# Output-projection banks moved into the attention tail, a new cross-attention order, and 32-row biases

## The diff under test

- `wo` banks 0 and 1 are computed inside the last two rounds of the attention, bank 4 before the last sums of squares; the other `wo` banks, the `h1T` transposes and the first two `mq` heads are interleaved, and `mq` 0 and 1 go by halves of the contraction.
- The steps of the cross-attention have another order on PE, DVE and ACT, and an Exp of a dummy value stands ahead of the first softmax, the Sqrt one at its end.
- The down bias no longer starts y in expert 0 but in expert 1 (`y_start`), from a 128-row layout, one 32-row tile for each bank.
- The gate and up biases take 32 rows instead of 128, and after each expert's down product both biases of the next expert are written. `b_gate_up` and `b_down` are laid out anew on the host.
- The router uses one bank for each token tile.

```diff
-CROSS = [("mq", 0), ("mq", 1), ("cS", 0), ("mq", 2), ("cS", 1), ("mq", 3), ("cS", 2), ("cT", 0), ("cS", 3), ("cT", 1),
-         ("cPV", 0), ("cT", 2), ("out", 0), ("cPV", 1), ("cT", 3), ("out", 1), ("cPV", 2), ("cPV", 3), ("out", 2)]
+CROSS = [("mq", 0), ("mq", 1), ("cS", 0), ("mq", 2), ("cS", 1), ("cT", 0), ("cS", 2), ("mq", 3), ("cPV", 0), ("cT", 1),
+         ("cS", 3), ("cT", 2), ("cPV", 1), ("out", 0), ("cPV", 2), ("cT", 3), ("out", 1), ("cPV", 3), ("out", 2)]
...
+        if q == HEADS + 1:
+            order.append(("wo", 1))
...
+        if q == HEADS:
+            order.append(("wo", 0))
...
-    stage("wo", 6)
-    stage("h1T", 2)
-    order.extend([("wo", 6), ("wo", 7), ("h1T", 2), ("h1T", 3)])
+    order.extend([("wo", 4), ("wo", 2), ("wo", 3), ("h1T", 0), ("wo", 5), ("h1T", 1), ("wo", 6), ("wo", 7), ("h1T", 2),
+                  ("h1T", 3)])
...
-    stage("router", 1)
+    stage("router", 2)
...
-        gatesT = work[0:E, 5888:5888 + S]
+        gatesT = work[:, 5888:5888 + P]
+        gates_twice = v3(route, TT, 9 * TT * E, 2 * TT * E)
...
-        chosen = aug[:, :].rearrange("p (b q s) -> p b q s", b=2, q=4)
+        chosen = aug[:, 0:2 * SEATS].rearrange("p (b s) -> p b s", b=2)
         bgu = work[:, 0:512]
-        bdown = work[0:E, 512:512 + D]
+        bdown = work[:, 6144:6656]
 
 
         filled = [sem(f"filled{i}") for i in range(BANKS)]
...
@@ -425,8 +430,9 @@
             wait_filled(sp, "cPV", MEM_HEADS - 1)
             load_gate(1, 1, 1)
             wait_filled(sp, "mo", 3)
-            load("b_down", bdown, dram("b_down", "o e n -> (o e) n"))
             load_down(1, 0)
+            sp.wait_ge(sumsq["h2"], 4)
+            load("b_down", bdown, A["b_down"])
 
             def refill(used, count, load_piece, *where):
                 sp.wait_ge(used, count)
...
 
+            def wo_part(i, cs, b):
+
+                t, grp, n = i // 4, i // 2 % 2, i % 2
+                for c in cs:
+                    mm = nc.tensor.matmul(b[:, :], oT_v[:, 4 * grp + c, t * P:(t + 1) * P],
+                                          w_o[:, 4 * grp + c, n * 512:(n + 1) * 512], start=(c == 0), stop=(c == 3))
+                return mm
+
+            def wo_bank(i):
+
+                wo_part(i, range(4), wait_bank(pe, "wo", i)).then_inc(fill_sem("wo", i), 1)
+
             for q in range(HEADS + 2):
+                if q == HEADS + 1:
+                    wo_bank(1)
                 if q < HEADS:
                     if q == HEADS // 2:
                         for j in range(4):
...
                     product("memkv", n, parts)
+                if q == HEADS:
+                    pe.wait_ge(loaded["w_o"], 16)
+                    for i in range(4):
+                        wait_drained(pe, "PV", i)
+                    wo_bank(0)
                 if 1 <= q <= HEADS:
                     turn(2 * q - 1)
                 if q == HEADS:
...
                         nc.tensor.matmul(o, l, r, start=first, stop=stop)
+            wo_bank(4)
             pe.wait_ge(squares_ready, 5)
             wait_drained(pe, "PV", HEADS - 1)
             product("oss", 0, square_sums(ss, (4, 7), 2))
 
-            pe.wait_ge(loaded["w_o"], 16)
-            for i in range(8):
-                t, grp, n = i // 4, i // 2 % 2, i % 2
-                b = wait_bank(pe, "wo", i)
-                product("wo", i, contract(b[:, :], [oT_v[:, 4 * grp + c, t * P:(t + 1) * P] for c in range(4)],
-                                          [w_o[:, 4 * grp + c, n * 512:(n + 1) * 512] for c in range(4)]))
-
-                if i in (5, 7):
-                    t = (i - 5) // 2
-                    for j in (4 * t + 2, 4 * t + 3):
-                        wait_drained(pe, "wo", j)
-                    tile_to_T("h1T", h_v, t)
+            def h1T_part(i):
+
+                t, k = i // 2, i % 2
+                transposes("h1T", i, [(P * c, P, h_v[:, t, (4 * k + c) * P:(4 * k + c + 1) * P]) for c in range(4)])
+
+            wo_bank(2)
+            wo_bank(3)
+            wait_drained(pe, "wo", 2)
+            h1T_part(0)
+            wo_bank(5)
+            wait_drained(pe, "wo", 3)
+            h1T_part(1)
+            wo_bank(6)
+            b = wait_bank(pe, "wo", 7)
+            wo_part(7, range(2), b)
+            wait_drained(pe, "wo", 6)
+            h1T_part(2)
+            wo_part(7, range(2, 4), b).then_inc(fill_sem("wo", 7), 1)
+
+            def mq_part(j, cs, b):
+
+                for c in cs:
+                    mm = nc.tensor.matmul(b[:, 0:S], w_mq[:, c, j * P:(j + 1) * P], aT_v[:, c, :],
+                                          start=(c == 0), stop=(c == DC - 1))
+                return mm
+
+            pe.wait_ge(loaded["w_mq"], 16)
+            b_mq = [wait_bank(pe, "mq", j) for j in range(2)]
+            for t in range(TT):
+                wait_drained(pe, "h1T", 2 * t)
+            mq_part(0, range(3), b_mq[0])
+            wait_drained(pe, "wo", 7)
+            h1T_part(3)
+            mq_part(0, range(3, 4), b_mq[0])
+            mq_part(1, range(4), b_mq[1])
+            for t in range(TT):
+                wait_drained(pe, "h1T", 2 * t + 1)
+            for j in range(2):
+                mq_part(j, range(4, 8), b_mq[j]).then_inc(fill_sem("mq", j), 1)
 
             def out_part(j, i):
...
@@ -718,17 +771,9 @@
                 return nc.tensor.matmul(b[:, :], moT[:, j, t * P:(t + 1) * P], w_mo[:, j, n * 512:(n + 1) * 512],
                                         start=(j == 0), stop=(j == MEM_HEADS - 1))
 
-            pe.wait_ge(loaded["w_mq"], 16)
-            for name, j in CROSS:
+            for name, j in CROSS[2:]:
                 if name == "mq":
-                    b = wait_bank(pe, "mq", j)
-                    for c in range(DC):
-                        if j == 0 and c % 4 == 0:
-                            for t in range(TT):
-                                wait_drained(pe, "h1T", 2 * t + c // 4)
-                        mm = nc.tensor.matmul(b[:, 0:S], w_mq[:, c, j * P:(j + 1) * P], aT_v[:, c, :],
-                                              start=(c == 0), stop=(c == DC - 1))
-                    mm.then_inc(fill_sem("mq", j), 1)
+                    mq_part(j, range(DC), wait_bank(pe, "mq", j)).then_inc(fill_sem("mq", j), 1)
                 elif name == "cS":
                     wait_drained(pe, "mq", j)
...
@@ -832,9 +877,18 @@
             def bias(u, p, b, start=True):
 
                 for n in range(2):
-                    mm = nc.tensor.matmul(b[64 * n:64 * n + 64, :], chosen[:, p, 2 * u + n, :], bgu,
+                    r = slice(32 * (2 * u + n), 32 * (2 * u + n) + 32)
+                    mm = nc.tensor.matmul(b[64 * n:64 * n + 64, :], chosen[r, p, :], bgu[r, :],
                                           start=start, stop=False, skip_group_check=True)
                 return mm
+
+            def both_biases(p):
+
+                for n in range(2):
+                    for u, b in enumerate((bank[A_BANK], bank[B_BANK])):
+                        r = slice(32 * (2 * u + n), 32 * (2 * u + n) + 32)
+                        nc.tensor.matmul(b[64 * n:64 * n + 64, :], chosen[r, p, :], bgu[r, :],
+                                         start=True, stop=False, skip_group_check=True)
 
             def half_rows(b, lhsT, w, arrived, count, used, full, first=True):
 
...
+                    mm = nc.tensor.matmul(bank_d[2 * E * t:2 * E * t + 2 * E, S:S + P], gates_twice[:, t, :], ident, start=True, stop=True)
                 mm.then_inc(gatesT_full, 1)
 
-            def y_start(t):
-
-
-                if t == 0:
-                    pe.wait_ge(loaded["b_down"], 16)
-                for n in range(2):
-                    wait_role(3 + 2 * t + n)
-                    nc.tensor.matmul(bank[Y_BANK[2 * t + n]][:, :], gatesT[:, t * P:(t + 1) * P],
-                                     bdown[0:E, n * 512:(n + 1) * 512], start=True, stop=False, skip_group_check=True)
+            def y_start():
+
+
+                pe.wait_ge(gatesT_ready, 1)
+                pe.wait_ge(loaded["b_down"], 16)
+                for i in range(4):
+                    wait_role(3 + i)
+                for i in range(4):
+                    nc.tensor.matmul(bank[Y_BANK[i]][:, :], gatesT[E * i:E * i + E, :], bdown[E * i:E * i + E, :],
+                                     start=True, stop=False, skip_group_check=True)
 
             def add_residual(t):
 
...
@@ -922,10 +975,13 @@
                 else:
                     projection(p, bank_a, w_gate[p], gate_loaded[p], (by_pair, by_pair), gate_used, gate_full)
                     pe.wait_ge(res_ready, g)
+                if second:
+                    y_start()
                 if p == 1 and not last:
                     for t in range(TT):
                         scatter(0, t)
-                bias(1, p, bank_b)
+                if first:
+                    bias(1, p, bank_b)
...
@@ -960,10 +1016,12 @@
```

(169 more changed lines are left out.)

## What the kernel has to compute

```python
mixed = concat([rmsnorm(o_fox, g_fox_out), rmsnorm(o_mla, g_mla_out)])
h = h + mixed @ w_o
h = h + memory_cross_attention(rmsnorm(h, g_mem_q), rmsnorm(mem, g_mem_kv), w_mem_q, w_mem_kv, w_mem_o)
# moe_ffn on t = rmsnorm(h, g_ffn)
logits = t @ w_router + b_router
gates = softmax over the top 4 of 32, placed by one_hot
for e in range(32):
    gu = t @ w_gate_up[e] + b_gate_up[e]
    gate, up = min(gu[:, :1024], 7), clip(gu[:, 1024:], -7, 7)
    act = gate * sigmoid(1.702 * gate) * (up + 1)
    y = y + gates[:, e:e+1] * (act @ w_down[e] + b_down[e])
out = rmsnorm(h + y, g_final)
```

## Baseline

| | |
|---|---|
| time, median of 3 (lowest to highest) | 1146.34 us (1143.9 to 1148.7) |
| the profiled execution's own time | 1144.19 us |
| its span in the trace | 1142.4 us |
| PE busy | 1103.2 us (97%) |
| DVE busy | 243.4 us (21%) |
| ACT busy | 167.9 us (15%) |
| HBM read over the span | 432.66 MB, 380 GB/s |
| chain that ended last | PE 68%, DMA 27%, DVE 2% |
| bias matmuls (line 835) | 66.6 us busy, 256 of them |

### One profiled run, no edit

One profiled execution on the slowest core, in us unless ns is written; L12 is line 12 of the kernel. 1 busy time (PEld: TensorE's weight loads), 2 busy tenths in 40 slices (PEclk: granted clock), 3 DMA queues, 4 the chain that ended last, 5 costly groups with the idle time before them and its releaser, 6 DMA issues.

```text
span 1142.4 us, 13313 instructions
## 1 busy us (share of the span) xinstructions
PE 1103.2 (97%) x5270; PEld 482.7 (42%) x5270; DVE 243.4 (21%) x643; ACT 167.9 (15%) x349; POOL 4.1 (0%) x11
## 2 busy tenths in 40 slices
PE   9999998999999999999999998999999999999997
PEld 5878747634343434343434242434333334242432
DVE  1337523311111111112112121212121212111112
ACT  1315504210110101010101010101010101010102
POOL 0000100000000000000000000000000000000000
PEclk9999999989999999999999999999999999999999
DMA  9455238489999999999999999999999999999996
GB/s 368 175 241 238 77 154 359 161 315 429 427 427 430 429 428 429 430 427 429 429 427 429 429 428 428 429 428 429 429 430 427 430 429 427 429 429 428 429 426 258
DMA packets 33030, 434.01 MB, mean 380 GB/s; under 512 B 3921, under 2 KB 4305, under 8 KB 6897
## 3 DMA queue, kind: packets, MB, share of 16 engines
q1 hardware_dynamic: 32432, 431.63, 89.6%
q10 hardware_dynamic: 576, 2.10, 0.5%
HBM read 432.66 MB, written 1.05 MB: 380 GB/s over the span
## 4 chain that ended last, share of the span: by engine, by line
PE 68%; DMA 27%; DVE 2%; issue 1%; SPq 1%; ACT 1%; DVEq 0%; POOL 0%; ACTq 0%; POOLq 0%
PE bank L846 38%; DMA slots<-in_w_gate_up 18%; PE bank L520 9%; DMA slots<-in_w_down 9%; PE bank L835 3%; PE bank L827 3%; PE bank L859 3%; PE bank L554 2%; PE bank L543 1%; PE bank L509 1%; PE bank L729 1%; PE bank L718 1%; PE bank L949 1%; DVE work L1375 1%; DVE work L1374 1%
## 5 line engine op out<-in xcount | busy, mean ns | idle before, releaser
L846 PE MATMUL bank<-slots,work 128*64 128x512 f32 x2016 | 450.5, 597 | 14.3 <-DMA slots<-in_w_gate_up 7.7
L846 PEld LDWEIGHTS bank<-slots,work 128*64 128x64 f32 x2016 | 140.7, 137 | 307.0 <-issue 271.8
L1363 DVE TENSOR_SCALAR work<-bank 128x512 f32<-128x512 f32 x32 | 22.1, 692 | 504.2 <-PE bank L846 500.6
L846 PE MATMUL bank<-mid,work 128*64 128x512 f32 x512 | 113.9, 594 | 5.1 <-DMA mid<-in_w_gate_up 5.0
L846 PEld LDWEIGHTS bank<-mid,work 128*64 128x64 f32 x512 | 35.8, 137 | 80.5 <-issue 67.9
L859 PE MATMUL bank<-work 64*128 64x512 f32 x256 | 67.9, 628 | 0.7 <-ACT work L1593 0.7
L835 PE MATMUL bank<-work,aug 128*64 128x512 f32 x256 | 66.6, 598 | 0.0
L1374 DVE TENSOR_SCALAR work<-bank 128x512 f32<-128x512 f32 x32 | 22.1, 691 | 202.0 <-PE bank L846 202.0
L827 PE MATMUL bank<-work,hres 128*128 128x128 f32 x480 | 58.5, 275 | 0.0
L846 PE MATMUL bank<-xm,work 128*64 128x512 f32 x256 | 57.9, 592 | 0.0
L846 PE MATMUL bank<-gains_late,work 128*64 128x512 f32 x256 | 57.7, 592 | 0.0
(11 more groups left out here) (210 smaller groups left out, 705.7 us busy)
## 6 DMA issues: line engine op xcount, KB each, us to landing
slots<-in_w_gate_up SPq DMA_DIRECT2D x64, 2048.0 KB, 28.1
slots<-in_w_down SPq DMA_DIRECT2D x62, 2048.0 KB, 21.4
mid<-in_w_gate_up SPq DMA_DIRECT2D x32, 2048.0 KB, 28.0
gains_late<-in_w_gate_up SPq DMA_DIRECT2D x16, 2048.0 KB, 28.7
xm<-in_w_gate_up SPq DMA_DIRECT2D x15, 2048.0 KB, 32.6
slots<-in_w_qk SPq DMA_DIRECT2D x1, 4096.0 KB, 25.7
slots<-in_w_mem_kv SPq DMA_DIRECT2D x1, 4096.0 KB, 14.3
slots<-in_w_o SPq DMA_DIRECT2D x1, 4096.0 KB, 22.3
```

The lines of the kernel that those rows point to most:

```text
L846: mm = nc.tensor.matmul(b[64 * n:64 * n + 64, :], lhsT(c), w[c // 4][:, c % 4, n * 512:(n + 1) * 512], start=(first and c == 0), stop=(c = ...
L1363: V.tensor_scalar(zg, bank[A_BANK][:, :], LIMIT, None, ALU.min).then_inc(gate_ready, 1)
```

## Measured

The edit saved 1.1% of the run time.

The changed kernel takes 1133.35 us (median of 4 runs, 1133.06 to 1133.73). The four runs of the kernel before that it is compared with have a median of 1147.48 us (1143.9 to 1148.7); the ratio is 0.9894, with a 95% interval of 0.9873 to 0.9914. Later runs of the kernel before, taken beside the experiments, have medians of 1144.31 us (19 runs, 1142.30 to 1148.81) and 1144.04 us (7 runs). Against those the gain is 11 us, and the two profiled spans differ by 11.1 us as well (1142.4 and 1131.3). So about 11 us are to be explained; the other 3 of the 14 us between the first two medians are spread of the kernel before.

A forecast was written before the change was run, and what follows sets the result against it. PE was taken to bound the attention and the weight stream the expert loop; 5 + 2.4 - 0.3 = 7.1 us off 1146.3 gave 1139.2 us, range 1134.5 to 1143.5.

The forecast's parts named there:

- The bound: Attention: PE sets the pace; expert loop: the weight stream at 429 GB/s, without a break from about 256 us on.
- The 32-row biases: In the expert loop: PE work they save only makes PE's waits for weights longer; counted as nothing.
- Earlier arrival: Attention tail, h1T transposes and cross-attention: 5 us of PE's 6.3 us idle time won back, bringing expert 0 forward.
- Expert 0: Down bias moved from expert 0 to expert 1: 2.4 us of its 4.7 us on the chain counted as gain.
- The larger bias load: The larger b_down load was to cost 0.3 us of the weight stream.
- The starting value: Time of the kernel before, from which the forecast subtracted its gain: 1146.3 us.

## Review

### Why the prediction was too small

The forecast was 1139.2 us, 7.1 us below, for two reasons: PE arrives earlier at the experts, and the weight stream runs dry for less time in expert 0. Measured were 1133.35 us, below the range of 1134.5 to 1143.5, and about 11 us below the kernel before. The main cause is the new order of the attention tail and the cross-attention: PE's first use of a gate buffer in expert 0, and with it the stream, comes 7.6 us earlier. The second is that the stream no longer runs dry behind it, 3.75 us. The frame of the forecast was right and both reasons are there. Two terms were too small, 5 for 7.6 us and 2.4 for 3.75 us, the second one for a reason that the forecast did not have, and the starting value was 2 us too high.

**The bound.** The forecast said that the weight stream sets the end from about 256 us on and that the time is decided by when it becomes continuous. That held. The stream moves 429 GB/s through the loop in both kernels, and with the biases of every later expert written twice, 27 us of PE work more, the kernel took 1136.3 us instead of 1133.4. The 32-row biases were counted as nothing for the loop, and the traces give them nothing there. One row was misread on the way: 41.89 us on the chain for a gate piece are the time of that transfer, and not time in which PE stands still. From 800 to 1100 us PE waited 12.7 us for pieces in all, 1.2 us at the longest.

**Earlier arrival, said 5 us, measured 7.6 us.** The first load into a freed gate buffer is issued at 221.82 us instead of 229.43. With the order of the cross-attention alone put back it comes 4.20 us later, with the tail of the attention alone put back 3.78 us later. The forecast took PE's idle time from the busy column, 6.3 us, and then counted a part of it as not recoverable. Both steps were wrong. The column counts the slow restart behind a hole as busy: four matmuls of the cross-attention take 1.10 us right behind a hole and 0.86 us elsewhere, and over the stage this hides 1.0 us of the 3.9 that the old order costs. And the change left almost nothing of the holes, 0.63 us in the tail and none from 170 to 210 us. The largest single hole by the column, 1.76 us, had a table load in it: in the kernel before, ACT loaded the table for Sqrt, 1.28 us at 193.86 us, ahead of the copy for which the next product waited. The changed kernel does that load behind the last copy of the stage, and loads the table for Exp ahead of the first softmax. The loads were moved together with the order and never alone, so what they are worth by themselves is an estimate: with the dummy activation behind it the load took 1.4 us, at most so much of the 1.76. By the Trainium skill, ScalarE: Activation LUTs, "What ACT_TABLE_LOAD costs", the load itself takes about 1283 ns whatever the set; this trace agrees, with 1.283 us.

**Expert 0, said 2.4 us, measured 3.75 us of stream.** The forecast took the two pairs of y matmuls at 1.91 and 2.76 us and let the activation's chain take back half, and the down product did start 2.3 us earlier relative to the first gate product (19.77 us behind it for 22.07). What it missed is the clock. In the kernel before, the granted clock fell from 1.00 to 0.50, from 2.4 to 1.2 GHz, at about 246 us, and the down product took 9.51 us instead of 7.0. The buffer that the stream was waiting for came free 4.7 us later than it does now, counted from the first gate buffer. With the down bias alone put back the clock fell in the same place, the product took 9.53 us, the stream lost 4.0 us, and the kernel took 1137.0 us. With the same four matmuls in the same places but over 128 rows instead of 32, the clock held, the product took 7.02 us, the stream lost about 0.5 us, and the kernel took 1135.2 us, although in that profile the clock had fallen once ahead of expert 0. So the time of the y matmuls, on which the 2.4 us were founded, is worth little by itself, and most of what this part gained is the product at full clock; that the 2.4 came within 1.4 us is in part luck. Why the clock fell stays open. The fall could be read ahead of the change, as 2.76 us beside 1.91 for the same two matmuls, and as a mean clock of 0.89 in the window from 230 to 250 us.

**The larger bias load, said 0.3 us, cost nothing that can be seen.** The load is issued at 210.80 us, behind a down piece, and by 218 us the stream stands still until the first gate buffer is free.

**The starting value.** The median of three runs, 1146.34 us, was 2 us above the 1144.3 and 1144.0 us of the later 26. The spread of the kernel before goes with the clock: of those 26 runs the seven at 1147.8 to 1148.8 us have a mean granted clock of 0.990 to 0.992, and the ten fastest, 1142.3 to 1143.65 us, one of 0.995 to 0.997. The changed kernel's four runs lie within 0.7 us. With the cross-attention or the tail put back the spread returns, 1136.7 to 1139.9 and 1136.4 to 1143.0 us, so part of what either is worth in the median, by estimate some 2 us of 5.8 and 5.5, are clock falls in some of the runs and not the order itself. Which matmuls are slow in those runs isn't shown, as only one run of each was profiled. Nor is it shown that the changed kernel is free of such falls: its work in expert 0 is the same as in those kernels, and four runs without a fall may be luck. By the Trainium skill, TensorE: Matmul & The Clock Gate, "Part 1: The HAM clock gate", the engine knows the two levels of 1.2 and 2.4 GHz, and the moment of a change varies from run to run of one kernel. The windows agree on the levels, 0.50 and 1.00, and of four profiles with the same work in expert 0 the clock fell there in two.

### What to carry to other kernels

When a stream of weights sets the end, ask only when its buffers come free for the first time, and compare two kernels by the distance between these first releases and the time that the stream needs for what lies between them. Here 27 us of PE work added to the loop cost 3 us at most, and 7.6 us taken from in front of the first releases were worth all of their 7.6. A busy column understates what short holes cost, so compare the chains; look in a hole not only for the order of matmuls but for a table load in front of the copy that is waited for. If one of two equal groups takes longer, read the granted clock there before taking its time as its cost.

### What was not expected of the hardware

- PE's clock fell to the 1.2 GHz level with no idle time in front of it, while it worked on transposes and matmuls that use 32 of 128 rows (0.50 for 6 us, and the 7.0 us product behind them in 9.5 us), in both profiles that have them; in the one profile with 128 rows in the same places it stayed at 1.00 there.
- It also fell in expert 0 in two profiles without those matmuls, where PE had waited 1.2 and 0.7 us for the activation (the down product 8.78 us), and held in two others with the same waits (7.09 us). What tells these apart stays open.
- The first group of matmuls behind a hole took some 0.24 us longer than the same group elsewhere (1.10 for 0.86 us, 1.96 for 1.72 us).
- Four bias matmuls over 32 rows each, in four row blocks, took 1.02 us together, eight records, where two over 128 rows had taken 0.86 us, four records.
